# Two-layer hybrid mixer and expert network: row groups, per-tile norms, peeled experts, stores in parts

**Profiler page.** The page is one execution under the profiler, slowest core; times in us unless marked ns, Lnnn a source line. Parts: engine busy times, 40 slices in busy tenths (PEclk is TensorE's granted clock), DMA queues, the critical chain, the costliest instruction groups (busy, mean ns, idle before and its releaser), DMA issues.

```text
span 1424.7 us, 22173 instructions
## 1 busy us (share of the span) xinstructions
PE 1351.7 (95%) x7110; PEld 1131.6 (79%) x7110; DVE 1101.6 (77%) x1295; ACT 933.4 (66%) x1274; POOL 173.8 (12%) x135
## 2 busy tenths in 40 slices
PE   6989989999998998799999999999999999999996
PEld 6979768888797886688788788788787887887884
DVE  5686675555477757698898998998988988988986
ACT  5545564444364454477787778777777878777784
POOL 0099400000003991000000000000000000000000
PEclk9999999999999999799999999999999999999998
DMA  8321156555251212389999899899999898998995
GB/s 320 112 89 60 60 167 212 184 191 183 83 193 53 81 60 95 112 288 349 323 372 337 328 372 332 335 352 350 333 352 359 324 356 320 358 347 327 374 325 209
DMA packets 97523, 355.25 MB, mean 249 GB/s; under 512 B 10960, under 2 KB 11360, under 8 KB 97344
## 3 DMA queue, kind: packets, MB, share of 16 engines
q1 hardware_dynamic: 97104, 352.99, 68.9%
q0 software_dynamic: 368, 1.57, 0.3%
HBM read 352.69 MB, written 1.84 MB: 249 GB/s over the span
## 4 chain that ended last, share of the span: by engine, by line
PE 89%; DVE 8%; ACT 1%; issue 1%; DMA 0%; SPq 0%; DVEq 0%; ACTq 0%
PE bank L831 75%; PE bank L1201 2%; PE bank L1151 2%; DVE wlo L378 2%; PE bank L970 1%; PE bank L1212 1%; PE bank L961 1%; PE bank L949 1%; DVE arena L1433 1%; PE bank L823 1%; DVE xsq L1329 0%; ACT xsq L496 0%; PE bank L890 0%; DVE arena L1437 0%; DMA vec<-in_vecs 0%
## 5 line engine op out<-in xcount | busy, mean ns | idle before, releaser
L378 DVE TENSOR_TENSOR wlo<-raw,whi 128x1024 fp32r<-128x1024 f32 x464 | 569.9, 1251 | 75.0 <-ACT whi L373 70.9
L373 ACT ACTIVATE whi<-raw 128x1024 fp32r<-128x1024 f32 x464 | 488.0, 1058 | 131.9 <-PE bank L831 65.8
L831 PE MATMUL bank<-whi,xhi 128*128 128x512 f32 (+1 forms) x1008 | 400.9, 398 | 6.4 <-ACT arena L514 3.2
L831 PE MATMUL bank<-whi,xlo 128*128 128x512 f32 (+1 forms) x1008 | 388.4, 385 | 0.0
L831 PE MATMUL bank<-wlo,xhi 128*128 128x512 f32 (+1 forms) x1008 | 386.4, 383 | 0.0
L378 DVE TENSOR_TENSOR wlo<-arena,whi 128x1024 fp32r<-128x1024 f32 x200 | 243.5, 1222 | 77.3 <-ACT whi L373 75.1
L373 ACT ACTIVATE whi<-arena 128x1024 fp32r<-128x1024 f32 x200 | 210.5, 1058 | 68.8 <-PE bank L831 59.2
L831 PEld LDWEIGHTS bank<-whi,xhi 128*128 128x128 f32 x1008 | 189.9, 188 | 44.3 <-issue 8.9
L831 PEld LDWEIGHTS bank<-whi,xlo 128*128 128x128 f32 x1008 | 189.7, 188 | 39.1
L831 PEld LDWEIGHTS bank<-wlo,xhi 128*128 128x128 f32 x1008 | 190.3, 189 | 35.8 <-issue 1.7
L831 PE MATMUL bank<-whi,hthi 128*128 128x512 f32 x440 | 174.7, 397 | 8.9 <-DVE htlo L1597 8.9
(11 more groups left out here) (274 smaller groups left out, 1307.0 us busy)
## 6 DMA issues: line engine op xcount, KB each, us to landing
raw<-in_wst SPq DMA_DIRECT2D x464, 512.0 KB, 5.2
arena<-in_wst SPq DMA_DIRECT2D x200, 512.0 KB, 5.1
con<-in_cons SPq DMA_DIRECT2D x1, 1414.0 KB, 11.2
h<-in_x SPq DMA_DIRECT2D x1, 1024.0 KB, 5.1
out_h<-h SPq DMA_DIRECT2D x1, 1024.0 KB, 5.1
lor<-in_lora SPq DMA_DIRECT2D x1, 768.0 KB, 12.0
ext_dram<-arena POOLq DMA_DIRECT2D x1, 768.0 KB, 6.6
bias<-ext_dram POOLq DMA_DIRECT2D x1, 512.0 KB, 7.2
```

The costliest lines, as they stand in the source:

```text
L373: e.activation(whi[:, n % HELD, :], landing(n), ACT.Copy).then_inc(sem("w_high"), 1)
L378: e.tensor_tensor(wlo[:, n % HELD, :], landing(n), whi[:, n % HELD, :].bitcast(F32), ALU.subtract).then_inc(sem("w_split"), 1)
L831: ins = mm(out_, a, b, start=start and n == 0, stop=stop_ and n == 2, skip_group_check=True)
```

**Timings so far.**

| What | us |
|---|---|
| median of three executions | 1422.41 |
| the profiled execution: time / span | 1426.52 / 1424.7 |
| busy: TensorE / VectorE / ScalarE / GpSimd | 1351.7 / 1101.6 / 933.4 / 173.8 |
| share of the chain: TensorE / VectorE / ScalarE | 89% / 8% / 1% |
| first projection of layer 0 starts | 18.29 |
| last residual add to next projection, mixers to dense network | 194.08 to 202.27 |
| the same, dense network to mixers | 390.14 to 398.11 |
| residual add before the routing starts / expert 0 starts | 577.09 / 603.51 |
| transposes of the last `hthi` of the last expert start | 1404.40 |
| granted clock of TensorE, mean (share of full speed) | 0.982 |

**Computes.**

```
h = x
for layer in range(2):
    z  = rms_norm(h, mix_norm_g) @ w_in           # 1024 -> 2832 columns
    ya = dilated attention, T5 bias (4 heads)     # columns    0.. 768
    yb = gated convolution of 31 taps             # columns  768..1280
    yc = RWKV-7, three loras (32, 32, 64 rows)    # columns 1280..2176
    yd = GLA, gk = log_sigmoid(gd @ g2 + gb) / 16, gd has 16 columns
    h  = h + concat(ya, yb, yc, yd) @ w_out
    hn = rms_norm(h, ffn_norm_g)
    if layer == 0:
        h = h + (silu(hn @ wg) * (hn @ wu)) @ wd  # 1024 -> 2816 -> 1024
    else:
        logits = hn @ router                      # 8 experts
        top, idx = top_k(logits, 2); gates = softmax(top)
        for each token: h += sum of gate_e * swiglu_e(hn)
```

**Change tried.**

- The three lora products use 32, 32 and 64 rows of TensorE in place of all 128, with a position for each; the four products that build the attention bias use 32 rows each at four positions.
- The 16 gate columns are appended to the 256 columns of GLA's value unit (272 wide, two banks); a short unit of 128 columns completes it. The gate is then transposed, copied and multiplied.
- Norms work per token tile: root, reciprocal, scaling and transposes of tile 0 come before those of tile 1. ScalarE and VectorE make the two parts straight from PSUM, gain included. The last two units of a projection are multiplied quarter by quarter, and each quarter is added as it is ready.
- Input tiles are loaded one by one; constants are issued by ScalarE.
- The routing logits are made from transposed raw `h`, with the gain in the router's weights, and scaled afterwards. The rank products are three in place of five.
- Experts 0 and 7 are written out around a loop of six. Expert 0 combines nothing, expert 7 gathers nothing, and the padding units are gone.
- The output is stored in four parts of 128 x 512.

```diff
...
-            sp.dma_start(h[:], x.rearrange("(t p) d -> p t d", p=P)).then_inc(sem("x_in"), 16)
-            sp.dma_start(con[:, 0:FIRST], cons[:, 0:FIRST]).then_inc(sem("con_in"), 16)
-            sp.dma_start(vec[:], vecs).then_inc(sem("con_in"), 16)
+            for t in range(T):
+                sp.dma_start(h[:, t, :], x[t * P:(t + 1) * P, :]).then_inc(sem(f"x_in{t}"), 16)
             for n in range(RAW):
...
-            stream(MOE_AT + RING, NE * F_UNITS + PAD - RING, MOE_AT + RING)
-            sp.wait_ge(sem("h_done"), 4)
+            stream(MOE_AT + RING, NE * F_UNITS - RING, MOE_AT + RING)
+            for n in range(4):
+                rows, cols = slice(n // 2 * P, (n // 2 + 1) * P), slice(n % 2 * 512, (n % 2 + 1) * 512)
+                sp.wait_ge(sem("M_acc"), 4 * (NE - 1) + n + 1)
+                sp.dma_start(out[rows, cols], h[:, n // 2, cols]).then_inc(sem("stored"), 16)
+            sp.wait_ge(sem("stored"), 64)
...
+            e.dma_start(vec[:], vecs).then_inc(sem("con_in"), 16)
 
...
-                if n == 0:
-                    e.wait_ge(sem("con_in"), 32)
                 for t in range(T):
                     if n == 0:
-                        e.wait_ge(sem("x_in"), 16)
+                        e.wait_ge(sem(f"x_in{t}"), 16)
                     else:
                         e.wait_ge(sem("h_first"), n) if t == 0 else e.wait_ge(sem("h_done"), n)
                     act(xs[:, t, :], h[:, t, :], ACT.Square, accum_out=ssq[:, t:t + 1]).then_inc(sem("ssq"), 1)
-                e.wait_ge(sem("ssq"), T * (n + 1))
-                act(rstd, ssq, ACT.Sqrt, scale=1.0 / D, bias=C("eps", 0, 1)).then_inc(sem("rms"), 1)
-                for u in units[0]:
-                    hi(e, u)
+                    if n == 0 and t == 0:
+                        e.wait_ge(sem("con_in"), 32)
+                    e.wait_ge(sem("ssq"), T * n + t + 1)
+                    act(rstd[:, t:t + 1], ssq[:, t:t + 1], ACT.Sqrt, scale=1.0 / D, bias=C("eps", 0, 1))\
+                        .then_inc(sem("rms"), 1)
+                    if t == 0 and n == 0:
+                        for u in units[0]:
+                            hi(e, u)
+                if n > 0:
+                    for u in units[0]:
...
-                    act(xhi[:, 2 * j:2 * j + 2, :], xnf[:, 2 * j:2 * j + 2, :], ACT.Copy).then_inc(sem("xhi"), 1)
+                    e.wait_ge(sem("xn_t"), 4 * n + j + 1)
+                    for k in (2 * j, 2 * j + 1):
+                        ins = act(xhi[:, k, :], bank[2 + j][:, (k % 2) * S:(k % 2 + 1) * S], ACT.Copy,
+                                  scale=V(n // 2, "mix_g" if n % 2 == 0 else "ffn_g", k))
+                    ins.then_inc(sem("xhi"), 1)
                 for u in units[1]:
...
                 if u - 1 in V_UNITS:
+                    return
+                if u == V_UNITS[0]:
+                    e.wait_ge(sem("D_vg"), L + 1)
+                    act(vgD[:, 0, :], bank[u % 2][:, 0:VG], ACT.Copy).then_inc(sem("z_out"), 1)
+                    e.wait_ge(sem("w_used"), unit(L, u) + 3)
+                    act(vgD[:, 1, :], bank[(u + 1) % 2][:, 0:VG], ACT.Copy).then_inc(sem("z_out"), 2)
                     return
...
-                zs_upto(L, 13, 16)
+                z_evac(L, 13)
+                hi(e, unit(L, 19))
+                hi(e, unit(L, 20))
+                e.wait_ge(sem("D_gt"), L + 1)
+                act(gdD[0:GATE, :], bank[7][0:GATE, 0:S], ACT.Copy).then_inc(sem("D_gd"), 1)
...
-                        for t in range(T):
-                            if j == 0 and kk == 0:
-                                e.wait_ge(sem("xs"), T * n + t + 1)
+                for t in range(T):
+                    if n < 3:
+                        e.wait_ge(sem("xs"), T * n + t + 1)
+                    else:
+                        e.wait_ge(sem("h_first"), 3) if t == 0 else e.wait_ge(sem("h_done"), 3)
+                    for j in range(4):
+                        for kk in range(2):
                             k = 2 * j + kk
                             c = (2 * kk + t) * P
-                            ins = e.transpose(bank[2 + j][:, c:c + P], xs[:, t, k * P:(k + 1) * P], ident)
-                    ins.then_inc(sem("xn_t"), 1)
+                            ins = e.transpose(bank[2 + j if n < 3 else R_BANK[j]][:, c:c + P], (xs if n < 3 else h)[:, t, k * P:(k + 1) * P],
+                                              ident)
+                        if t == T - 1:
+                            ins.then_inc(sem("xn_t"), 1)
...
+            def value_gate(L, n):
+
+                s, u = n % HELD, V_UNITS[0]
+                assert s + 2 < HELD
+                e.wait_ge(sem("w_split"), n + 3)
+                for t in range(T):
+                    e.wait_ge(sem("z_out"), Z_UNITS * L + u - 1 + t)
+                    for k in range(KD):
+                        w = [a_[:, s:s + 3, :].rearrange("p u c -> p (u c)")[:, k * VG:(k + 1) * VG]
+                             for a_ in (whi, wlo)]
+                        ins = three(bank[(u + t) % 2][:, 0:VG], w,
+                                    [a_[:, k, t * P:(t + 1) * P] for a_ in (xhi, xlo)], k == 0, k == KD - 1, False)
+                    ins.then_inc(sem("D_vg"), 1) if t == 0 else ins.then_inc(sem("w_used"), 3)
...
-                            ins = three(bank[b][:, :], w, [a_[:, k, t * P:(t + 1) * P] for a_ in (xhi, xlo)],
-                                        j == 0 and i == 0, j == 3 and i == 1, False)
-                    if T - 1 in tiles:
+                for i in range(2):
+                    e.wait_ge(sem("w_split"), unit(L, Z_UNITS + 2 * j + i) + 1)
+                    for part in range(4 if j < 3 else 0):
+                        ins = part_of(L, j, i, part)
+                    if j < 3:
                         ins.then_inc(sem("w_used"), 1)
-                    elif i == 1:
-                        ins.then_inc(sem("y_first"), 1)
+                for part in range(4 if j == 3 else 0):
+                    for i in range(2):
+                        ins = part_of(L, j, i, part)
+                        if part == 3:
+                            ins.then_inc(sem("w_used"), 1)
+                        elif i == 1:
+                            ins.then_inc(sem("h_part"), 1)
...
-                    for i in range(PAIRS):
-                        ins = mm(bank[2 + q][:, i * S:(i + 1) * S], lor[:, L, q, i * P:(i + 1) * P], lin,
-                                 start=True, stop=True)
-                ins.then_inc(sem("C_lora"), 1)
+                for i in range(PAIRS):
+                    for q, rows in enumerate((slice(0, 32), slice(32, 64), slice(64, 128))):
+                        ins = mm(bank[2 + q][:, i * S:(i + 1) * S], lor[rows, L, q, i * P:(i + 1) * P], lin[rows, :],
+                                 start=True, stop=True, tile_position=(rows.start, 0))
+                        if i == PAIRS - 1:
+                            ins.then_inc(sem("C_lora"), 1)
                 zs_upto(L, 11, 12)
...
+                ins.then_inc(sem("D_gt"), 1)
                 for n in range(8):
                     i, t, m = n // 4, n // 2 % 2, n % 2
...
-                e.wait_ge(sem("z_out"), Z_UNITS * L + UD0 + 5)
-                mm(bank[7][:, 0:S], g2s[:, L, :], gdD[0:16, :], start=True, stop=True).then_inc(sem("D_gk"), 1)
+                e.wait_ge(sem("D_gd"), L + 1)
+                mm(bank[6][:, 0:S], g2s[:, L, :], gdD[0:16, :], start=True, stop=True).then_inc(sem("D_gk"), 1)
 
                 for l in range(LEVELS):
...
                 for hh in range(4):
-                    ins = mm(bank[2 + hh][:, 0:3 * P], rel[:, hh, :], bkt[0:32, :], start=True, stop=True)
+                    rows = slice(32 * hh, 32 * hh + 32)
+                    ins = mm(bank[2 + hh][:, 0:3 * P], rel[rows, :], bkt[rows, :], start=True, stop=True,
+                             tile_position=(32 * hh, 0))
                 ins.then_inc(sem("ext_mm"), 1)
...
+                    if q == 4 and not last:
+                        e.wait_ge(sem("M_selts"), at(ex, 1, v + 1))
+                        gather_half(0, ex, v + 1)
+                    if q == 6 and not last:
+                        gather_half(1, ex, v + 1)
...
-                gather_half(0, None, v0)
-                gather_half(1, None, v0)
-                tok = slice(0, P)
-                with e.Fori(0, NE) as ex:
...
+                gather_half(0, None, NE * again)
+                gather_half(1, None, NE * again)
+                expert(again, 0)
+                with e.Fori(0, NE - 2) as ex:
+                    expert(again, 1, ex)
+                expert(again, NE - 1)
+                combine(NE * again + NE - 1)
...
-                    ins = mm(bank[6 + t][:, 0:NE], xnf[:, k, t * P:(t + 1) * P], rou[:, k, :],
+                    ins = mm(bank[L_BANK[t]][:, 0:NE], xnf[:, k, t * P:(t + 1) * P], rou[:, k, :],
...
```

(154 more changed lines are left out.)

372 lines of the change are left out of this document (173 added, 199 removed).

**Estimate beforehand.** TensorE, 95% busy and holding 89% of the chain, was taken to bound the kernel. Small gains at the seams summed to about 34 us, taken as 32 for cover by other engines: 1390 us, range 1382 to 1400.

**Outcome.** Run time went down by 2.4%.

The changed kernel takes 1390.97 us, the median of four executions (1388.99 to 1391.95), beside 1422.22 us of the kernel before on the same chip: a ratio of 0.9762, 95% interval 0.9731 to 0.9792. By the medians the change is worth 31.3 us: the profiled execution of the kernel before was slower than its median (1426.52 us), and that of the changed kernel was its slowest (1391.95).

What follows compares the result with a forecast made beforehand.

Steps and rivals of the forecast that it cites:

- Mixers: Both layers' mixers: a gate unit is 24 products of 2.88 us plus its split; 1.5 us saved per layer, 3 in all.
- Start: Before the first projection, taken to start at 18.29: per-tile loads and norms, constants on a second queue, 3 us off.
- Bias products: Products building the attention bias, 2.77 us: shrink to about a third if row groups run together, saving 2 us.
- Loras: Lora products, 2.61 us per layer: shrink to about a third with row groups, saving 3.5 us for two layers.
- Norms: Last residual add to next projection, about 8 us twice: quarter adds and per-tile work save 2.5 us each, 5 in all.
- Routing: Last add to expert 0: transposing raw h, weight splits off VectorE's path and two fewer rank products save 8 us.
- Peeling and end: First and last experts lose an empty combine and two gathers, 5.4 us; end without padding splits, less to store, 4.5 us.
- The way to a slower kernel: Gate path stalling TensorE in both mixers, unrolled code waiting at each expert: over 35 us of stalls, 1428 us, chance 0.02.

**Why the prediction was right: its total, and which of its terms were not.**

**The outcome.** The changed kernel takes 1390.97 us; 1390 was forecast, in a range of 1382 to 1400. That the total came out so near is in good part luck: the mixers gave 11.8 us more than forecast, and start, loras and norms together 13.0 less. The largest single cause, and the main one, is the gate unit merged into the value unit, with the schedule that goes with it: with the gate in a unit of its own again and all else left changed, the kernel took 1403.46 us (ratio to the kernel before 0.9839, the changed one 0.9762), and the span was 12.8 us longer, of the 34.6 us by which the spans of the kernels before and after differ (11 us by the ratios). Most of the rest came from the way to expert 0 (8.8 us), the end (6.0) and the peeled experts (4.5), as the traces place it; these three weren't undone as wholes.

**Mixers: the step that failed, on the side of the gain.** The forecast priced the gate unit by its 24 products of 2.88 us and set 1.5 us a layer. Measured were 4.9 us in layer 0 and 9.9 in layer 1 behind the loras. The step that failed is the price: the unit's own product stood for what it pushed behind other work. As a unit of its own (unit 15) the gate put the split of unit 16 behind VectorE's masks (4.87 and 2.66 us), so 24 products, the value products and the gate product waited, and VectorE waited 2.90 us for the gate product in turn. The stretch from VectorE's first mask in the RWKV mixer to the first product of that mixer's loop over levels fell from 25.5 to 18.9 us in both layers, and with the gate apart it was 25.5 again. Splitting unit 16 ahead of the masks with the gate apart won 3.9 and 2.9 us of that stretch and nothing in the time (ratio 0.9836): ScalarE then stood 7.2 us before a load, and products behind the stretch ran at a lower clock (in layer 1 the first 32 of the loop took 6.3 us for 3.8, at a granted 0.50 for 1.00). The order is part of the cause; how the rest divides between the unit's work and the schedule is open. Layer 0 gained less than layer 1: behind the first level product its way to the end of the projection is 3.1 us longer than before, while layer 1's is 2.0 us shorter. About 1.9 of the 3.1 us stand in three VectorE operations that ran while GpSimd worked on the convolution (last section).

**Start: a misread row.** The forecast took 18.29 us for the first projection's start and 3 us off it. The first unit had begun at 13.97 before; 18.29 was the second unit, which had waited for its split. In the changed kernel the first unit begins at 16.31, later than before: ScalarE splits three weight units, as they land (7.67 to 11.29 us), between the squares of tile 0 and tile 1. With these splits behind both squares it began at 12.99 and the span was 3.4 us shorter (ratio 0.9738 for 0.9762, intervals that overlap).

**Bias products: right.** Four products on four groups of 32 rows took 0.86 us in place of 2.77.

**Loras: failed.** A third of 2.61 us a layer was forecast; they took 2.52. They alternate between groups of 32 and of 64 rows, and at each of three switches, and at the return to 128 rows, the weight load stood idle for 0.33 us, 1.3 us in all. With the four 32-row products first, two stops fewer, they took 2.12: the two 64-row products, which use the same rows, loaded weights for 0.73 us there, as long as the four on 32 rows. The Trainium skill, page "TensorEngine Tiling (Array Packing)", section "Tiling Modes", says that changing the tiling mode, not only the tile, drains TensorE; by that rule, the trace agrees, in a stop of 0.33 us per switch. The bias products, all of one size, show no stop among them.

**Norms: failed.** 2.5 us each were forecast. At the dense network the gap from the projection's end to the first product did shrink, from 8.2 to 6.8 us, and at the start of layer 1 from 8.0 to 7.35. But VectorE adds all four quarters before it scales tile 0, and ScalarE's three splits (2.94 us) stood ahead of the input's. TensorE was idle for 2.49 us, and its granted clock was then 0.50 over 196 to 200 us, which is the 1.2 GHz level of 1.2 and 2.4, so that the first 72 products took 19.5 us for 16.6; the norm with the dense network came out 1.8 us longer than before. With the splits behind the input the dense network ended 4.5 us sooner, but at the next norm the gap grew by 4.3 us, as VectorE, which splits the low part of a weight unit there first, now waited for ScalarE's late high part, and the time didn't fall (ratio 0.9790).

**Routing: right in size, wrong in make-up.** 8 us were forecast, 8.8 measured. Making the logits from raw `h`, named first as the source, is 1.9 of them (with the scaled input the stretch from the last projection to expert 0 was 19.6 us in place of 17.7). The three weight splits that left VectorE's path had ended at 588.9 before, when the logits' products ended at 588.6: they had cost about 0.3 us. The fewer rank products gave 0.7. The larger gains were 3.0 us ahead of the logits (adds by quarter and tile 0's share of the work done early) and 2.0 in the gathering, whose two halves overlap; these parts are read from the traces and were not undone one by one.

**Peeling and end: right, the second undersized.** The experts lost 4.5 us of the 5.4, the empty combine and two gathers. The end lost 6.0 in place of 4.5: 3.5 us until the last combine, which waits for no splits now, 1.0 from its first product to the end of the last add (its products take 0.39 us where they took 0.63, at a granted clock of 0.52) and 1.6 behind the last add, with 256 KB left to store.

**The way to a slower kernel** (the gate's copy, transpose and product stalling TensorE, and waits in the unrolled experts) didn't happen: the gate product starts at 77.88, 10.4 us earlier than before, and the experts run on TensorE without a gap of note.

**What to carry to other kernels.**

Price a unit of work that several engines share by what it pushes behind the busiest stretch of the next engine, not by its own product: 2.88 us of products stood for a stretch 6.6 us longer per layer. When a norm or a routing is cut into tiles, read each engine's queue for what stands between the tiles; at the dense network three weight splits left ahead of the input's kept back 4.5 us, and moving them in every norm alike only shifted the wait to the next one. And a gain of 2 or 3 us at a seam counts only once the stretch behind it has been read with its granted clock.

**What the runs showed that I had not expected.**

- A gap can cost more than itself. Before, with 8.2 us from the projection to the dense network, its transposes ran at a granted clock of 0.57 and the products behind them at 1.00; in the changed kernel, with 6.8 us, the transposes had 1.00 and the products behind the 2.49 us in which TensorE stood idle 0.50, so that the first 72 products, 16.6 us before, took about 19.5. With the three splits moved and 1.28 us idle there, they ran at 1.00 again.
- GpSimd's convolution slows single VectorE operations between tiles in SBUF. In layer 0 the subtraction that makes `xlo` took 1.76 us at 149.52, while GpSimd had a `TENSOR_TENSOR` from 149.46 to 150.73; in layer 1 it took 0.68. It and the two operations ahead of it (1.47 and 1.65 us) took 4.9 us in layer 0, where the same three took 3.0 in the kernel before (0.94, 1.41, 0.68) and 3.8 with the gate unit apart. In all three kernels they ran while the convolution was still going on, so how they fall on GpSimd's operations decides, and the 1.9 us are no sure price of finishing the mixer sooner. The Trainium skill, page "SBUF — State Buffer", section "SBUF: two separate sides", says that a VectorE operation with two SBUF inputs and a GpSimd operation that reads SBUF take one shared port pair by turns, each for its whole length; the trace agrees, as the 1.08 us more are about what was left of GpSimd's 1.27 us.

```profile
149.46 1.27 POOL L1416 TENSOR_TENSOR arena<-xnf,arena 128x512 f32<-128x512 f32 x1
```

```profile
149.52 1.76 DVE L1470 TENSOR_TENSOR xlo<-xnf,xhi 128x512 fp32r<-128x512 f32 x1
```
